# Decay rows in bf16, v turned a step later, gather and gated picks signalled apart, Newton step on ScalarE

## What was changed

- Decay rows: the row of cumulated log-decays (fp32) is split by VectorE into three bf16 parts that lie on partitions 0, 32 and 64, and one bf16 product over 80 partitions adds them up and spreads them over the 128 partitions; before, it was one fp32 product over 16 partitions. The mask is added by a bf16 product as before. ScalarE's two copies become five operations of VectorE and one copy of ScalarE.
- The transposes of v (`v_tokens`) stand one step later in TensorE's stream, and their evacuations one step later in ScalarE's.
- In the MoE, the gather has a semaphore of its own; the transposes of the gated picks wait for and signal others. VectorE computes positions before gates, and the gates of the first expert after its plain picks. The fourth residual product stands behind the rank products.
- Layer norm: the Newton step that refines 1/sqrt(var) is made by ScalarE (Square, Identity, Copy) and no longer by four small operations of VectorE; VectorE makes -0.5 * var in one more operation.
- The rare second pass for full experts shares semaphores; it doesn't run with these inputs.

```diff
@@ -45,6 +45,7 @@
 BLK = 32
 INV = VH * NT
 GROUPS = VH // 4
+G_ROWS = 2 * 32 + VH
 SOLVE_BANKS = (2, 3, 6, 7)
 O_BANKS = ((4, 5), (6, 7), (0, 1), (2, 3))
 EARLY = 5
@@ -211,10 +212,11 @@
         rbias = sb("rbias", [P, NE])
         stats = sb("stats", [P, NT, TILES, 6])
         mv = sb("mv", [P, NT, 2])
-        spread = sb("spread", [P, NT, 3])
-        eps = sb("eps", [P, 1])
+        spread = sb("spread", [P, NT, 4])
+        eps = sb("eps", [P, 2])
         mask_bf = sb("mask_bf", [P, P], BF16)
         ident_bf = sb("ident_bf", [P, 3, P], BF16)
+        head_bf = sb("head_bf", [P, VH], BF16)
         psum = [ctx.enter_context(nc.psum_tensor(f"bank{i}", [P, HALF], F32)) for i in range(8)]
 
         def k(name):
@@ -295,7 +297,9 @@
         r = area(16, [VH, NT, GD])
         go = r
         ba_T = area(28, [SEQ])
-        g_row = area(30, [3, P])
+        g_rest = area(29, [SEQ])
+        g_mid = area(30, [SEQ], BF16, 2)
+        g_row = area(30.5, [3, P], BF16, 2)
         xc = area(32, [2, 2, TAPS - 1 + SEQ])
         cv = area(36.0625, [2, 2, SEQ])
         ce = area(40.0625, [2, 2, SEQ])
@@ -579,7 +585,8 @@
                 pool.dma_start(dst[:, 1], b.partition_broadcast(P)).then_inc(ln_in, 16)
 
             nc.gpsimd.memset(flag[:], 0).then_inc(init, 1)
-            nc.gpsimd.memset(eps[:], GDN_EPS).then_inc(init, 1)
+            nc.gpsimd.memset(eps[:, 0:1], GDN_EPS)
+            nc.gpsimd.memset(eps[:, 1:2], 1.5).then_inc(init, 1)
             pool.wait_ge(proj_ps, 1)
             load_ln(0, a["mix_ln_g"][0], a["mix_ln_b"][0])
             pool.dma_start(rw[:], a["router_w"].rearrange("(p j) e -> p j e", j=DJ)).then_inc(small_in, 16)
@@ -765,9 +772,11 @@
                     last = mm(psum[6][:, t * NE:(t + 1) * NE], lgT[:, t], k("stack"), start=True, stop=True)
                 last.then_inc(lg_ps, 1)
 
-                for h in range(TILES):
+                def residual(h):
                     mm(psum[h][:], k("alpha"), x[:, :, h * Q:(h + 1) * Q], start=True, stop=False)
 
+                for h in range(3):
+                    residual(h)
                 pe.wait_ge(a_sb, layer + 1)
                 r = psum[6]
                 mm(r[:, 0:NE], upper_b[:], both_b[:, 0], start=True, stop=True)
@@ -782,12 +792,14 @@
                 for t in range(NT):
                     by_j = x[:, t].rearrange("p (q j) -> p j q", j=DJ)
                     for h in range(TILES):
-                        mm(psum[4][h * CAP:(h + 1) * CAP, 0:Q].rearrange("p (c q) -> p c q", c=2), pick[:, b, t],
+                        last = mm(psum[4][h * CAP:(h + 1) * CAP, 0:Q].rearrange("p (c q) -> p c q", c=2), pick[:, b, t],
                            by_j[:, h::TILES], start=(t == 0), stop=(t == NT - 1), tile_position=(0, h * CAP))
+                last.then_inc(s.gathered, 1)
+                pe.wait_ge(s.gpick, wait + s.e)
                 for t in range(NT):
                     last = transpose(psum[5][:, t * P:(t + 1) * P],
                                      gpick[:, b, t].rearrange("p d s -> p (d s)"), ident)
-                last.then_inc(s.gathered, 1)
+                last.then_inc(s.gpT_ps, 1)
 
             def turn_tokens(s, wait):
 
@@ -945,15 +957,15 @@
                 def decay_rows(hk):
 
                     if hk == 0:
-                        pe.wait_ge(gr_sb, 2)
+                        pe.wait_ge(gr_sb, 4)
                         pe.wait_ge(cw_sb, 1)
                     else:
                         pe.wait_ge(dt_sb, 4 * hk)
                     for e in range(2):
                         h = 2 * hk + e
                         bank = psum[6 + e][:, 0:384]
-                        mm(bank, ident[0:VH, h:h + 1].to_broadcast([VH, P]),
-                           g_row[0:VH].rearrange("p x c -> p (x c)"), start=True, stop=False)
+                        mm(bank, head_bf[0:G_ROWS, h:h + 1].to_broadcast([G_ROWS, P]),
+                           g_row[0:G_ROWS].rearrange("p x c -> p (x c)"), start=True, stop=False)
                         last = mm(bank, mask_bf[:], ident_bf[:].rearrange("p x c -> p (x c)"), start=False, stop=True)
                     last.then_inc(row_ps, 1)
 
@@ -1012,13 +1024,14 @@
                         decay_sums()
                     if 2 <= n < 10:
                         squares(n - 2)
-                    if n >= 10:
-                        v_tokens(n - 2)
-                v_tokens(14)
+                    if n >= 11:
+                        v_tokens(n - 3)
                 for i in range(4):
-                    if i == 1:
-                        v_tokens(15)
+                    if i == 0:
+                        v_tokens(13)
                     z_block(i)
+                    if i < 2:
+                        v_tokens(14 + i)
                     for e in range(2):
                         products(1, 2 * i + e)
 
@@ -1157,11 +1170,16 @@
                 return do(o, i, ACT.Copy, **kw)
 
             def inverse_root(n):
+
                 for t in range(NT):
-                    var, r = spread[:, t, 0:1], spread[:, t, 1:2]
-                    act.wait_ge(var_sb, 2 * n + t + 1)
-                    own.link(do(r, var, ACT.Ln))
-                    do(r, r, ACT.Exp, scale=-0.5).then_inc(rstd_sb, 1)
+                    var, r, w, half = (spread[:, t, i:i + 1] for i in range(4))
+                    act.wait_ge(var_sb, 2 * (2 * n + t + 1))
+                    act.wait_ge(init, 2)
+                    own.link(do(w, var, ACT.Ln))
+                    own.link(do(r, w, ACT.Exp, scale=-0.5))
+                    own.link(do(w, r, ACT.Square))
+                    own.link(do(w, w, ACT.Identity, scale=half, bias=eps[:, 1:2]))
+                    do(r, r, ACT.Copy, scale=w).then_inc(rstd_sb, 1)
 
             def evacuate_xT(n):
                 for b in range(3):
@@ -1307,24 +1325,22 @@
                             decays(2 * (n - 6) + e)
                     if n < 16:
                         taps(n)
-                    if n == 3:
-                        act.wait_ge(gr_ps, 1)
-                        row = psum[4][0:VH, 0:SEQ].rearrange("p (x c) -> p x c", x=2)
-                        copy(g_row[0:VH, 0:2], row).then_inc(gr_sb, 1)
-                        copy(g_row[0:VH, 2], row[:, 1]).then_inc(gr_sb, 1)
+                    if n == 4:
+                        act.wait_ge(gr_sb, 3)
+                        copy(g_row[0:G_ROWS, 2], g_row[0:G_ROWS, 1]).then_inc(gr_sb, 1)
                     if 1 <= n <= 8:
                         m = n - 1
                         act.wait_ge(si_sb, m + 1)
                         if m >= 2:
                             act.wait_ge(ss_ps, m - 1)
                         do(sq[:, m % 2], gq[:, m // 4, 2 * (m % 4):2 * (m % 4) + 2], ACT.Square).then_inc(sq_sb, 1)
-                    if n >= 10:
-                        evacuate_v(n - 10)
+                    if n >= 11:
+                        evacuate_v(n - 11)
                 act.wait_ge(si_sb, 16)
-                gate_z(0)
-                evacuate_v(7)
-                for i in range(1, 4):
+                for i in range(4):
                     gate_z(i)
+                    if i < 2:
+                        evacuate_v(6 + i)
 
                 def part(q, n=1):
                     return slice(q * BLK, (q + n) * BLK)
@@ -1429,14 +1445,8 @@
 
                 def scaled(t):
 
-                    var, r, w = (spread[:, t, i:i + 1] for i in range(3))
                     dve.wait_ge(rstd_sb, 2 * n + t + 1)
-
-                    own.link(v.tensor_tensor(out=w, in0=r, in1=r, op=ALU.mult))
-                    own.link(v.tensor_tensor(out=w, in0=w, in1=var, op=ALU.mult))
-                    own.link(v.tensor_scalar(out=w, in0=w, scalar1=-0.5, scalar2=1.5, op0=ALU.mult, op1=ALU.add))
-                    own.link(v.tensor_tensor(out=r, in0=r, in1=w, op=ALU.mult))
-                    v.scalar_tensor_tensor(out=x[:, t], in0=y[:, t], scalar=r, in1=shift, op0=ALU.mult,
+                    v.scalar_tensor_tensor(out=x[:, t], in0=y[:, t], scalar=spread[:, t, 1:2], in1=shift, op0=ALU.mult,
                                            op1=ALU.add).then_inc(x_ready, 1)
 
                 gain, shift = (lnp_gdn if n == 2 else lnp)[:, 0], (lnp_gdn if n == 2 else lnp)[:, 1]
@@ -1460,6 +1470,8 @@
                     own.link(v.bn_aggr(mv[:, t], stats[:, t, 0:pieces]))
                     v.tensor_scalar(out=spread[:, t, 0:1], in0=mv[:, t, 1:2], scalar1=LN_EPS, scalar2=None,
                                     op0=ALU.add).then_inc(var_sb, 1)
+                    v.tensor_scalar(out=spread[:, t, 3:4], in0=mv[:, t, 1:2], scalar1=LN_EPS, scalar2=-0.5,
+                                    op0=ALU.add, op1=ALU.mult).then_inc(var_sb, 1)
                     gained(t)
                     if t == 0 and n % 2 == 0:
 
@@ -1528,6 +1540,7 @@
                         own(v.tensor_copy(ident_bf[:, 0], ident))
                         own(v.memset(ident_bf[:, 1], 0.0))
```

(74 more changed lines are left out.)

## What the kernel has to compute

```python
def layer_norm(x, g, b):
    mu = xf.mean(-1, keepdims=True)
    var = jnp.square(xf - mu).mean(-1, keepdims=True)
    return (xf - mu) * lax.rsqrt(var + LN_EPS) * g + b

def gated_delta_rule(q, k, v, g, beta):          # g: log-decay per head and token
    gc = jnp.cumsum(g.reshape(bsz, nh, n, c), axis=-1)
    diff = gc[..., :, None] - gc[..., None, :]
    decay = jnp.where(lower, jnp.exp(jnp.where(lower, diff, 0.0)), 0.0)
    l_mat = jnp.where(strict, jnp.einsum('...ik,...jk->...ij', kb, k) * decay, 0.0)
    sol = lax.linalg.triangular_solve(l_mat + eye, rhs, ...)
    attn = jnp.einsum('...ik,...jk->...ij', q, k) * decay
    ...                                          # scan over chunks with u, w = sol

def gdn_mixer(x, ...):
    qkv, z, b, a = jnp.split(x @ w_in, ...)
    qkv = jax.nn.silu(causal_dwconv(qkv, conv_w))
    g = -jnp.exp(a_log) * jax.nn.softplus(a + dt_bias)
    ...                                          # rms norm of o, gated by silu(z), @ w_out

def moe_ffn(x, ...):
    scores = jax.nn.sigmoid(xf @ router_w)
    ...                                          # best group, then top 2 of its 8 experts
    gate = jnp.take_along_axis(scores, expert, axis=1)
    gate = gate / gate.sum(-1, keepdims=True)
    hb = jax.nn.silu(xb @ w1[e]) * (xb @ w3[e]); y = hb @ w2[e]
    out = sum over a token's two experts of gate * y
```

## The kernel as it stood

| what | value |
|---|---|
| time before, median of 3 runs | 1413.79 us (1413.59 to 1413.86) |
| profiled execution, its own time | 1413.0 us |
| span of its trace | 1411.2 us |
| mean granted TensorE clock | 0.947 of full speed |
| busy: TensorE / VectorE / ScalarE | 1158.4 / 399.5 / 224.1 us |
| DMA, mean over the span | 327 GB/s (461.21 MB) |
| a 2 MB expert unit into the ring, issue to landing | 40.7 us (median) |

### Its profile

The page is one execution under the profiler, slowest core; times in us unless marked ns, Lnnn a source line. Parts: engine busy times, 40 slices in busy tenths (PEclk is TensorE's granted clock), DMA queues, the critical chain, the costliest instruction groups (busy, mean ns, idle before and its releaser), DMA issues. The chain is left out here.

```text
span 1411.2 us, 34086 instructions
## 1 busy us (share of the span) xinstructions
PE 1158.4 (82%) x14947; PEld 728.1 (52%) x14947; DVE 399.5 (28%) x1126; ACT 224.1 (16%) x589; POOL 14.4 (1%) x28
## 2 busy tenths in 40 slices
PE   8898889867677677869999899988988777677685
PEld 4444456544444444548778458444555444444443
DVE  1344512111111111134358753133111111111114
ACT  0123111100000000114432114101110001000011
POOL 0000100000000000010000000000000000000000
PEclk9999899999999999989999999999999999999998
DMA  9931699999999999955133332649999999999995
GB/s 361 380 120 60 268 393 428 426 424 429 424 427 428 424 427 426 424 222 179 62 118 120 120 128 83 254 197 423 426 424 427 428 424 427 426 427 426 425 427 212
DMA packets 63140, 461.21 MB, mean 327 GB/s; under 512 B 3824, under 2 KB 4000, under 8 KB 30320
## 3 DMA queue, kind: packets, MB, share of 16 engines
q1 hardware_dynamic: 61680, 455.92, 78.7%
q0 software_dynamic: 1408, 4.56, 0.9%
HBM read 459.41 MB, written 1.05 MB: 326 GB/s over the span
## 5 line engine op out<-in xcount | busy, mean ns | idle before, releaser
L825 PE MATMUL bank<-ring,arena 128*32 128x128 f32 x5888 | 204.9, 294 | 125.0 <-DMA ring<-in_moe_w 102.8
L825 PEld LDWEIGHTS bank<-ring,arena 128*32 128x32 f32 x5888 | 178.6, 115 | 147.4 <-DMA ring<-in_moe_w 91.7
L1157 ACT ACTIVATE arena<-bank 128x256 f32<-128x256 f32 (+4 forms) x184 | 78.0, 426 | 360.3 <-PE bank L788 146.4
L1651 DVE SCALAR_TENSOR_TENSOR gated<-gated,bank 128x128 f32<-128x128 f32 x64 | 18.4, 288 | 412.0 <-ACT gated L1231 412.0
L785 PE MATMUL bank<-x,arena 128*32 128x256 f32 x1024 | 130.8, 637 | 4.3 <-DVEq L1612 4.3
L825 PE MATMUL bank<-arena 128*32 128x128 f32 x2048 | 76.5, 306 | 59.3 <-DMA arena<-in_moe_w 59.2
L928 PE MATMUL bank<-xy,ring 128*128 128x256 f32 x512 | 115.8, 384 | 0.0
L928 PEld LDWEIGHTS bank<-xy,ring 128*128 128x128 f32 x512 | 97.1, 193 | 13.5 <-issue 0.8
L825 PEld LDWEIGHTS bank<-arena 128*32 128x32 f32 x2048 | 65.7, 120 | 66.8 <-DMA arena<-in_moe_w 65.6
L1231 ACT ACTIVATE gated<-bank 128x128 f32<-128x128 f32 x64 | 17.7, 277 | 450.5 <-PE bank L825 450.5
L806 PE MATMUL bank<-arena 32*128 32x256 f32 x1056 | 84.0, 432 | 4.0 <-issue 2.8
(11 more groups left out here) (231 smaller groups left out, 1020.0 us busy)
## 6 DMA issues: line engine op xcount, KB each, us to landing
ring<-in_moe_w SPq DMA_DIRECT2D x125, 2048.0 KB, 40.7
arena<-in_moe_w SPq DMA_DIRECT2D x63, 2048.0 KB, 40.0
ring<-in_gdn_w_in SPq DMA_DIRECT2D x12, 2048.0 KB, 9.1
ring<-in_ab_w_in SPq DMA_DIRECT2D x5, 2048.0 KB, 22.7
ring<-in_gdn_w_out SPq DMA_DIRECT2D x4, 2048.0 KB, 8.5
held<-in_moe_w SPq DMA_DIRECT2D x2, 2048.0 KB, 16.9
ring<-in_ab_w_out SPq DMA_DIRECT2D x2, 2048.0 KB, 25.9
xy<-in_moe_w SPq DMA_DIRECT2D x2, 2048.0 KB, 20.7
```

What stands on the lines that cost most here:

```text
L825: last = mm(psum[5][h * CAP:(h + 1) * CAP, m * FH:(m + 1) * FH], xeT[:, j], slot_tile(slots[m])[:, j, h // 2 * SEQ + h % 2:(h // 2 + 1) * ...
L1157: return do(o, i, ACT.Copy, **kw)
```

## A guess before measuring

The prediction took the weight stream as limit in both expert stages and TensorE in the delta-net stage. Its terms, 8.6 + 4.3 + 2.6 + 3.8 = 19.3 us saved, gave 1394.5 us, range 1387 to 1403 us.

## Timing with the edit

The kernel now needs 1.2% less time.

The changed kernel took 1397.12 us (median of 4 runs, 1395.81 to 1398.77), the kernel before 1413.82 us (1413.59 to 1414.36). The ratio is 0.9882, 95% interval 0.9865 to 0.9899: 16.7 us faster. The profiled execution took 1397.67 us, with a span of 1395.9 us and a granted clock of 0.948.

A forecast was written before the change was run, and what follows sets the result against it.

The forecast's parts named there:

- The decay rows: Delta-net stage: 0.6 us off each of sixteen fp32 product pairs, 9.6 us, less about 1 us waiting for ScalarE: 8.6 us.
- v a step later: Before the first z block: removes TensorE's wait and the slow block, 7.3 us, of which perhaps 3 return: 4.3 us.
- Whatever brings the first release forward brings the end forward: Both expert stages: the weight stream is the limit, so an earlier first slot release brings the end forward by as much.
- The MoE part: Both expert stages, way to the first gather: reordered work and earlier copy release save 1.3 us each, 2.6 us.
- The layer norms: Newton step off VectorE: 1.3 us from each of two norms behind experts, about 0.6 from each other: 3.8 us.
- the two GDN terms: Delta-net stage: the gains of 8.6 us from the bf16 row products and 4.3 us from turning v later.
- The rival: Delta-net stage: TensorE stops often, its clock falls, slow blocks and waits eat the gain, 1418 us; chance of slower 0.03.

## Afterwards

### Why the prediction was right, and where it was not

The kernel became 16.7 us faster (1413.82 to 1397.12 us, ratio 0.9882, interval 0.9865 to 0.9899); the prediction was 19.3 us and 1394.5 us. The main cause is the GDN stage, where TensorE sets the pace: its stretch from the first decay row to the last output product got 12.5 us shorter (267.2 to 254.7 us), 6.9 by the bf16 rows and 5.6 by turning v a step later. Point by point:

- **The decay rows: right in kind, too large by a fifth.** The prediction counted 0.6 us off each of sixteen fp32 pairs and 1 us of new waiting, 8.6 us. With the rows alone put back the kernel took 1405.3 us, and the stretch from first to last row went from 44.0 to 50.9 us: 6.9 us. Both parts of the term were too small: from the first head's first product to the second head's, TensorE spent 0.84 + 0.26 = 1.10 us before and 0.32 after, from the second head's to what follows 1.01 and 0.34, about 11.6 us for sixteen heads, but its waits for ScalarE's exponentials rose from 0.6 to 5.3 us. The largest wait, 3.76 us, is in step 6 of the projections, behind the first pair of heads, where ScalarE loads a table of 1.28 us for a logarithm and another for an exponential before it makes the first decays. With the logarithm replaced by a scaled copy, so that no table is loaded there, this wait fell to 1.60 us, the clock behind it stayed at 1.00 (0.82 with the loads), and the stretch fell to 40.2 us. The prediction put 1 us on new waiting; its rows are of a later step, where no table is loaded. That fp32 costs TensorE a multiple of bf16 is stated by the Trainium skill, "FP8 and Floating Point Precision", section "TensorE Precision Notes": true fp32 takes four passes through the array. The trace agrees in kind, with 0.84 us against 0.16 for the same 384 columns, a factor of five.
- **v a step later: right, and 1.3 us more than said.** The prediction took away the wait of 4.86 us ahead of the first z block (the last blocks of the projection, 16 products each) and the slow block behind it (9.47 us, then 7.03) and gave 3 us back, because TensorE then meets VectorE. Measured: 5.6 us from the last row to the first inverse product; with v alone put back the wait was 4.85 us and the block 9.62 us again. What came back was 1.82 us ahead of the third z block, where TensorE waits for VectorE's masked product behind the eliminations. The place was foreseen, the size was 1.2 us too high.
- **"Whatever brings the first release forward brings the end forward": wrong in the second MoE stage.** The prediction saw the DMA engines at rest while the last output products of the GDN stage ran, and concluded that they stay so until the first expert gives a slot back. They don't. The end of the output products frees slots: in the kernel before four loads go out between 943 and 949 us and a fifth at 952, and they keep the queue busy beyond the first release at 967.7 us. The windows of the kernel before show it (stretch, its us, busy time by engine, clock, DMA share, GB/s):

```profile
948.00:953.00 5.00, 4.14 (x27) 3.00 (x28) 1.77 (x5) 1.04 (x3) 1.05 (x2) 0.50 1.06 451
953.00:958.00 5.00, 5.00 (x9) 2.41 (x10) 3.86 (x28) 1.51 (x2) 0.00 (x0) 0.60 0.99 410
958.00:963.00 5.00, 2.60 (x23) 0.65 (x21) 3.16 (x16) 0.00 (x0) 0.00 (x0) 1.00 0.98 413
963.00:968.00 5.00, 3.88 (x101) 3.02 (x100) 1.32 (x5) 0.77 (x2) 0.00 (x0) 1.00 1.06 446
```

  The stream is full from there on, so it counts from the output products. TensorE's timelines show the same 425.6 us later, at its last long wait for a load: first the kernel before (last output product at 942.6 us, first release 25.0 us behind it), then the changed kernel with the decay rows put back (932.1 us, release 22.5 us behind it):

```profile
1368.22 2.05 PE L825 MATMUL bank<-arena 128*32 128x128 f32 x64 [2.75 <-DMA arena<-in_moe_w]
```

```profile
1357.63 2.99 PE L835 MATMUL bank<-arena 128*32 128x128 f32 x64 [2.76 <-DMA arena<-in_moe_w]
```

  In eight traces of the kernel before, the changed kernel and its variants this wait ends 425.6 to 425.8 us behind the last output product, whether the release came 22.5 or 25.1 us behind it. All that lies between the two (the layer norm, the router, the first gather) is free there, and so are the 0.6 us that the prediction gave to the layer norm ahead of this router. The GDN stage's gain did reach the stream whole, as said, because the output products came earlier with it.
- **The MoE part, 1.3 us in each stage: the sum of 2.6 us was near, by luck.** The second stage gave nothing, the first more than said. From the first x written to the last gather it took 442.8 us before, 441.7 with the MoE part alone put back and 438.3 to 440.4 with it in. Here the prediction's rule holds: the release came 1.2 to 2.1 us earlier, and the DMA engines, which were short of work around it before the change (a share of 0.82 and 283 GB/s from 182 to 186 us), are full after it (1.02, 430 GB/s). The kernel with the part put back took 1397.65 us, which isn't apart from the changed kernel's 1397.12 and 1398.66.
- **The layer norms, 3.8 us: right for the two behind the experts, nothing seen of the other two.** The two behind the experts got 1.4 us shorter each (from the last statistics to the last x 5.2 us before, 3.8 after). Of the two ahead of the routers, the second finishes x 0.5 us sooner behind the last output product (4.1 us in place of 4.6), but ScalarE starts its copies of x 1.58 us after the variance in place of 0.53, since its chain of five operations stands ahead of them, and in the second stage the stream covers it anyway. Of the 1.4 us behind the first experts only 0.6 had reached the first row in this pair of traces; the stretch from that norm's last x to the first row varies by more (52.4 to 55.1 us over eight traces). And the 1.4 us of the last norm are made up for by 1.5 us that the changed kernel loses ahead of it: from the last output product to the last x it was 464.2 us before and 464.4 after. The loss shows in every variant, so it belongs to no single part, and its cause stays open. With the Newton step alone put back that stretch took 465.8 us and the kernel 1400.3 us.

The two traces differ by 15.4 us up to the last x: 3.1 ahead of the first row (the first MoE stage and the norm behind it), 6.9 from the rows, 5.6 from v, and 0.2 lost behind the last output product. The medians differ by 16.7 us; a difference of 1.3 us between the two is within what executions of one kernel vary by. So the total of 19.3 us was near partly by luck: v brought 1.3 us more than said and the rows 1.7 less. The chance of 0.94 for faster rested on the two GDN terms, and both came out on the right side. The rival, a falling clock that eats the gain, appeared only in small. It was also thinly priced: from 1394.5 to its 1418 us it needed 23.5 us, four slow blocks are 10 of them, and the waits that would make up the rest had no figures.

### What to carry to other kernels

When an operation on the pacing engine gets faster, look for the engine that it will now wait for, and look at the first turn of the loop apart from the middle ones: the one-time work (table loads, a norm) stands there. Before crediting a shorter way to the first release of a buffer, check whether the transfers already in flight outlast it: in this kernel they do in the second MoE stage and don't quite in the first. A queue at rest some 30 us earlier says nothing. And move a consumer behind other ready work instead of waiting for it: the wait costs more than its own length where the clock falls with it (4.86 us, and 2.4 more in the block behind).

### What the runs showed of the hardware

- After a wait of TensorE of 4.85 us the clock fell in both traces that had one (a z block of 7.03 us took 9.47 and 9.62 us), and after one of 3.76 us it was 0.82 in the 8 us behind, in both traces of the changed kernel. After one of 1.82 us it fell in one trace of six (8.02 us) and stayed in the others. Such a drop costs 1 to 2.5 us and comes at different places in the same code: the stretch from the first inverse product to the last output product took 125.5 us in most traces and 123.8 in one whose clock stayed up there. That such drops make the runs of one kernel spread (over 3 us for the changed one) is likely but not shown.
- A logarithm followed by an exponential loaded two tables, 1.28 us each, in step 6 of the projections. The Trainium skill, "ScalarE: Activation LUTs", section "Table sets: the hidden batching unit", states that ln and then exp need only one load, since one set holds both. The trace agrees where the kernel loads that set by name: in the layer norms the logarithm and the exponential start 0.24 us apart (929.61 and 929.85 us) with no load between them. In step 6 it doesn't, and two loads were made. Loading that set by name in step 6 was not tried.
